# Half of an attention layer's output product as partial products among the differential heads, put back by unit products

**Trace summary.** The page is one execution under the profiler, slowest core; times in us unless marked ns, Lnnn a source line. Parts: engine busy times, 40 slices in busy tenths (PEclk is TensorE's granted clock), DMA queues, the critical chain, the costliest instruction groups (busy, mean ns, idle before and its releaser), DMA issues.

```text
span 3200.8 us, 40435 instructions
## 1 busy us (share of the span) xinstructions
PE 2814.4 (88%) x16443; PEld 1833.8 (57%) x16443; DVE 1329.2 (42%) x2724; ACT 655.8 (20%) x1508; POOL 244.0 (8%) x368
## 2 busy tenths in 40 slices
PE   6996888899888888759888799999998887999998
PEld 3544787454333333324545558888744555588887
DVE  3625454462111111246545347754447443333443
ACT  2133222101011110122321223310123213233100
POOL 0000000001111111112010011100021100100000
PEclk9998999999899999879987599999999975999999
DMA  6112544158999997631101026532221010222220
GB/s 218 53 49 87 183 160 159 55 203 326 421 398 400 414 405 300 257 118 54 40 14 53 27 80 223 211 124 95 69 85 41 27 53 1 79 69 89 99 101 31
DMA packets 146382, 469.88 MB, mean 147 GB/s; under 512 B 15341, under 2 KB 28299, under 8 KB 120087
## 3 DMA queue, kind: packets, MB, share of 16 engines
q1 hardware_dynamic: 126383, 416.29, 34.1%
q0 software_dynamic: 18912, 50.36, 4.2%
q10 hardware_dynamic: 904, 0.66, 0.1%
HBM read 460.90 MB, written 26.28 MB: 152 GB/s over the span
## 4 chain that ended last, share of the span: by engine, by line
PE 46%; DVE 7%; ACT 2%; issue 1%; SPq 0%; DMA 0%; POOL 0%; ACTq 0%; DVEq 0%; POOLq 0%
PE ps_l L2570 38%; PE ps_l L3081 2%; PE ps_l L76 2%; DVE pT_notsel_l L3058 1%; DVE small_l L3056 1%; PE ps_l L3381 1%; PE ps_l L3283 1%; DVE pT_notsel_l L3048 1%; PE ps_l L3163 0%; PE ps_l L159 0%; DVE small_l L3400 0%; ACT work_l L3144 0%; PE ps_l L3290 0%; PE ps_l L3117 0%; DVE pT_notsel_l L2827 0%
## 5 line engine op out<-in xcount | busy, mean ns | idle before, releaser
L2570 PE MATMUL ps_l<-ring_l,hT_l 128*128 128x512 f32 (+3 forms) x1536 | 602.3, 541 | 13.8 <-ACT arena_l L2898 7.3
L2570 PEld LDWEIGHTS ps_l<-ring_l,hT_l 128*128 128x128 f32 x1536 | 301.5, 205 | 242.4 <-issue 200.0
L2091 PE MATMUL ps_m<-w_m,gatheredT_m 128*64 128x512 f32 (+1 forms) x784 | 293.1, 640 | 45.1 <-issue 42.7
L2570 PE MATMUL ps_l<-hT_l,ring_l 128*128 128x256 f32 (+1 forms) x1088 | 262.9, 392 | 6.0 <-ACT hT_l L2754 2.7
L2570 PEld LDWEIGHTS ps_l<-hT_l,ring_l 128*128 128x128 f32 x1088 | 205.0, 190 | 45.8 <-issue 10.1
L2570 PE MATMUL ps_l<-ring_l,arena_l 128*128 128x256 f32 x1024 | 224.3, 379 | 0.7 <-ACT arena_l L168 0.7
L2570 PEld LDWEIGHTS ps_l<-ring_l,arena_l 128*128 128x128 f32 x1024 | 194.4, 190 | 28.0 <-ACT arena_l L168 1.6
L2091 PEld LDWEIGHTS ps_m<-w_m,gatheredT_m 128*64 128x64 f32 (+1 forms) x784 | 103.6, 163 | 170.5 <-issue 168.1
L2204 DVE TENSOR_TENSOR silu_m<-silu_m,ps_m 128x256 f32<-128x256 f32 x42 | 17.7, 422 | 370.4 <-ACT silu_m L2156 370.4
L369 PE MATMUL ps_a<-arena_a,ring_a 128*128 128x512 f32 (+2 forms) x496 | 169.7, 518 | 0.9 <-DVE arena_a L517 0.9
L2091 PE MATMUL ps_m<-hT_m,gatheredT_m 128*64 128x512 f32 (+1 forms) x272 | 134.4, 652 | 18.7 <-issue 18.4
(11 more groups left out here) (586 smaller groups left out, 4091.9 us busy)
## 6 DMA issues: line engine op xcount, KB each, us to landing
ring_l<-in_mlp_w SPq DMA_DIRECT2D x32, 2048.0 KB, 8.2
w_m<-in_exp_w_gate SPq DMA_DIRECT2D x49, 1024.0 KB, 13.8
w_m<-in_exp_w_up SPq DMA_DIRECT2D x49, 1024.0 KB, 17.2
w_m<-in_exp_w_down SPq DMA_DIRECT2D x49, 1024.0 KB, 13.1
ring_a<-in_mod_w SPq DMA_DIRECT2D x12, 2048.0 KB, 8.9
pT_notsel_l<-in_mod_w POOLq DMA_DIRECT2D x24, 1024.0 KB, 5.6
ring_a<-in_w_mod SPq DMA_DIRECT2D x9, 2048.0 KB, 8.8
hT_m<-in_exp_w_gate SPq DMA_DIRECT2D x17, 1024.0 KB
```

The source lines that it names most:

```text
L2091: mm = pe_.matmul(PS[h * rows:(h + 1) * rows, 2, :], hg[s % 2][:, k, h * rows:(h + 1) * rows], gu_w[w][:, k, :, :], start=k == 0, stop=k = ...
L2570: mm = pe_.matmul(out, lhsT, rhs, start=start, stop=stop, **group)
```

**Starting point.**

| what | value |
|---|---|
| median of 3 runs | 3203.52 us |
| profiled execution, its own time | 3202.58 us |
| span of its profile | 3200.8 us |
| TensorE busy (matmuls) | 2814.4 us, 88% of the span |
| VectorE busy | 1329.2 us, 42% |
| ScalarE busy | 655.8 us, 20% |
| GpSimd busy | 244.0 us, 8% |
| TensorE's mean granted clock | 0.923 |
| share of TensorE in the chain that ended last | 46% |

**Computes.**

```python
def hybrid_layer(x, cond, pos, layer_idx, ...):
    ...
    h = rms_norm(x, attn_pre_g) * (1.0 + scale1) + shift1
    proj = h @ w_in
    (a_q, ..., b_q, b_k, b_v, b_g, c_q, c_k, c_v, c_a, c_g, d_q, d_k, d_v) = jnp.split(proj, ...)
    y_a = head_norm(dsa_mixer(...), g_a, False, dt)
    y_b = jax.nn.silu(b_g) * head_norm(retention_mixer(...), g_b, True, dt)
    y_c = jax.nn.silu(c_g) * head_norm(gla_mixer(...), g_c, True, dt)
    y_d = head_norm(diff_mixer(...), g_d, False, dt) * (1.0 - lam_init)
    y = jnp.concatenate([y_a, y_b, y_c, y_d], axis=-1) @ w_out      # each y_* has 256 columns
    x = x + gate1 * rms_norm(y, attn_post_g)
    h = rms_norm(x, mlp_pre_g) * (1.0 + scale2) + shift2
    y = jnp.square(jax.nn.relu(h @ mlp_w1)) @ mlp_w2
    return x + gate2 * rms_norm(y, mlp_post_g)

def diff_mixer(q, k, v, ...):          # 4 heads, 2 score maps each, blocks of 128 queries
    ...
    p = jax.nn.softmax(s, axis=-1)
    w = p[:, :, 0] - lam * p[:, :, 1]
    return jnp.einsum("bhqs,bshd->bqhd", w, v)
```

**Modification.** Mixer c gets three fill products after each level instead of two, so that all 208 projections are issued before mixer d. The blocks of y of mixers a and b (k = 0 to 3) are turned ahead of mixer d, and the half of the output product that needs only them runs as 8 partial products (4 tiles by 2 halves of the columns, 4 products of 512 columns each) in bank 7 inside mixer d: one product before each score, three before the turn of the probabilities, one before the values. ScalarE copies each partial product to SBUF. After mixer d, a product with the unit matrix brings each part back into its output bank, and the second half of the output product is summed on it.

```diff
+        def part_of(t, half):
+            return TB[:, 8 + t, :] if half == 0 else proj[:, t, at(A_K):at(A_K) + 512]
+        def out_parts():
+            w = take()
+            for n, (t, half) in enumerate(PARTS):
+                if n:
+                    pe_.wait_ge(part_ev.sem, part_ev.at(n))
+                for k in range(4):
+                    mm = product(PS[:, 7, :], hT[:, k, t * P:(t + 1) * P], w[:, k, half * 512:(half + 1) * 512], start=k == 0, stop=k == 3)
+                    if k == 3:
+                        mm.then_inc(part_mm.sem, part_mm.up())
+                    yield
+        def part_act(name):
+            while part_ev.n - part_ev.base < part_marks[name]:
+                n = part_ev.n - part_ev.base
+                act_.wait_ge(part_mm.sem, part_mm.at(n + 1))
+                act_.activation(part_of(*PARTS[n]), PS[:, 7, :], ACT.Copy).then_inc(part_ev.sem, part_ev.up())
+        def out_begin_pe(t):
+            for half in range(2):
+                pe_.matmul(PS[:, 2 * t + half, :], ident, part_of(t, half), start=True, stop=False)
+        def out_rest_pe(w, t, ks):
+            for k in ks:
+                for half in range(2):
+                    mm = product(PS[:, 2 * t + half, :], hT[:, 4 + k, t * P:(t + 1) * P], w[:, k, half * 512:(half + 1) * 512],
+                                 start=False, stop=k == 3)
+            if ks[-1] == 3:
+                mm.then_inc(back1.mm.sem, back1.mm.up())
...
                     gla_level_pe(i, lev)
-                    fill(2, 176)
+                    fill(3)
...
-            fill_to(176)
+            fill_to(8 * len(FILL))
             mark("diff")
             pe_.wait_ge(ga_ev.sem, ga_ev.at(UNITS * NT))
             for b in range(4):
                 turn_d_pe(b)
-                fill(1)
+            pe_.wait_ge(f_ev.sem, f_ev.at(len(FILL)))
             pe_.wait_ge(pv_ev.sem, pv_mm.n)
+            for k in range(4):
+                y_turn_pe(k)
+            parts[0], parted[0] = out_parts(), 0
             pe_.wait_ge(turn.copied.sem, turn.turned.n)
-            mark(("diff", 0))
             diff_scores_pe(0)
+            pe_.wait_ge(yturn.copied.sem, yturn.turned.n)
             for i in range(NT):
                 for n in range(4 * i + 1, min(4 * i + 5, 4 * NT)):
-                    fill(2)
-                    mark(("diff", n))
+                    part(1, n)
                     diff_scores_pe(n)
+                part(3, ("probs", i))
                 diff_probs_pe(i)
+                part(1, ("values", i))
                 diff_values_pe(i)
-            fill_to(8 * len(FILL))
-            mark("all")
-            pe_.wait_ge(f_ev.sem, f_ev.at(len(FILL)))
+            part(4 * len(PARTS), "all")
+            pe_.wait_ge(df_exp.sem, df_exp.at(32))
+            pe_.wait_ge(part_ev.sem, part_ev.at(len(PARTS)))
+            out_begin_pe(0)
+            out_begin_pe(1)
             pe_.wait_ge(pv_ev.sem, pv_mm.n)
-            for k in range(6):
+            for k in (4, 5):
                 y_turn_pe(k)
+            pe_.wait_ge(turn.copied.sem, turn.turned.n)
+            out_begin_pe(2)
             pe_.wait_ge(yturn.copied.sem, yturn.turned.n)
-            pe_.wait_ge(df_exp.sem, df_exp.at(32))
             w = take()
-            for t in range(3):
-                for k in range(4):
-                    for half in range(2):
-                        back1.one(hT, w, 0, 1, k, t, half)
+            out_rest_pe(w, 0, (0, 1))
+            out_rest_pe(w, 1, (0, 1))
             for k in (6, 7):
                 y_turn_pe(k)
+            out_rest_pe(w, 2, (0, 1))
             pe_.wait_ge(yturn.copied.sem, yturn.turned.n)
-            for k in range(4):
-                for half in range(2):
-                    back1.one(hT, w, 0, 1, k, 3, half)
-            w = take()
             for t in range(3):
-                back1.tile_pe(hT, w, 1, t)
-            norm2.pe(0)
-            back1.tile_pe(hT, w, 1, 3)
-            norm2.pe(1)
-            norm2.pe(2)
+                out_rest_pe(w, t, (2, 3))
+            out_begin_pe(3)
+            out_rest_pe(w, 3, (0, 1, 2, 3))
+            for t in range(3):
+                norm2.pe(t)
...
             for b in range(4):
                 turn_act(TB[:, 2 + b, :])
+            for k in range(4):
+                y_turn_act(k)
             for i in range(NT):
                 for n in range(4 * i, 4 * i + 4):
-                    fill_act(("diff", n))
+                    if n:
+                        part_act(n)
                     diff_exp_act(n)
+                if i + 1 < NT:
+                    part_act(4 * i + 4)
+                part_act(("probs", i))
                 probs_act(i, pv_mm.at(12 + i))
+                part_act(("values", i))
...
-            for k in range(KD):
+            part_act("all")
+            for k in range(4, KD):
                 y_turn_act(k)
```

More of the change, by code:

```diff
@@ L3694, in mlp_dve, with part @@
             add_dve("21", PAIRS - 1)
+        part_mm, part_ev = sig("part_mm"), sig("part_ev")
+        PARTS = [(t, half) for t in range(NT) for half in range(2)]
+        def part_of(t, half):
[10 more added lines that the diff above has]
+                    yield
+        parts, parted, part_marks = [None], [0], {}
+        def part(n, name=None):
+            for _ in range(min(n, 4 * len(PARTS) - parted[0])):
+                next(parts[0])
+                parted[0] += 1
+            if name is not None:
+                part_marks[name] = parted[0] // 4
+        def part_act(name):
[13 more added lines that the diff above has]
+                mm.then_inc(back1.mm.sem, back1.mm.up())
         DG, PAIRS_IN, W2_FIRST = 4, 4, 19
@@ L4052, in scalar_attention @@
                 turn_act(TB[:, 2 + b, :])
+            for k in range(4):
+                y_turn_act(k)
             for i in range(NT):
                 for n in range(4 * i, 4 * i + 4):
-                    fill_act(("diff", n))
+                    if n:
+                        part_act(n)
                     diff_exp_act(n)
+                if i + 1 < NT:
+                    part_act(4 * i + 4)
+                part_act(("probs", i))
                 probs_act(i, pv_mm.at(12 + i))
+                part_act(("values", i))
                 if i == 2:
-                    fill_act("all")
                     silu_act(C_G, len(FILL))
-            for k in range(KD):
+            part_act("all")
+            for k in range(4, KD):
                 y_turn_act(k)
```

**Forecast.** The prediction took TensorE to bound the stretch. Per layer, +15 (linear attention) - 7 (differential stage) - 21 (end) + 3 (pace and early turns) = -10 us; two layers -20, so 3184 us, range 3148 to 3226.

**After the run.** Run time went down by 2.3%.

The kernel after takes 3132.61 us (median of 4 runs, 3129.44 to 3135.43), the kernel before 3206.53 us in the runs beside it (3201.67 to 3212.16). The ratio is 0.9769, with a 95% interval of 0.9748 to 0.9789: 2.3% faster, some 74 us. The forecast was 3184 us with a range down to 3148, so the direction was right and the gain is over three times the one forecast.

The account below looks back on a forecast made before the run.

Parts of the forecast that it names:

- Projections into the linear-attention stage: Gated-linear-attention stage: 32 projections of 256 columns moved in cost 18 us, about 15 after unfilled levels are used, per layer.
- The clock of the differential stage: Differential stage: full-width bursts restore the clock for about half; output products 44 us, other products about 10 us shorter.
- Idle time filled: Differential stage: output products before the turns of the probabilities fill 13 us of TensorE's idle time per layer.
- The end: End of each layer: 32 products leave, minus 28 us, 8 unit products come in, plus 7: minus 21 us.
- early turns and pace: Faster pace of three tiles' ends and the four early turns give back about 3 us per layer.
- The bound of a full clock: Differential stage: if the clock stays full throughout, the gain is near 50 us.
- The other side: Differential stage: clock stays at half, parts cost 60 us, stage loses 19, time 3236 us; slower given 0.23.

**Why the predicted gain was too small.**

The forecast was 3184 us, with a range of 3148 to 3226; the kernel took 3132.61 us. The main cause of the gain: the 32 output products of each layer cost no time where they were put, because most of TensorE's waits and the half clock in the differential heads' stage went away with them. With nothing to fill (the kernel before with all projections issued ahead of that stage), the stage took 70.0 us in layer one at a granted clock of 0.56; with the 32 products in it as the change places them it took 67.2 us at 0.97. So nearly all that leaves the end of the layer is gained (80.6 to 57.5 us), and the 28 projections that used to make the stage 95.7 us long are paid for once, in the linear-attention stage ahead, which grew by 15.6 us. In the kernel's time, issuing the projections ahead was worth 20 us by itself (3184.8 against 3204.65 us beside it), and the partial products on top of that the other 52.

Point by point, per layer:

- **Projections into the linear-attention stage, forecast +15 us: the sum was right, in part by luck.** Measured +15.6 and +14.5. The forecast was 18 us of products less 3 us for steps that had stood unfilled; the trace shows 12.3 us more busy time, with the clock of that stage rising from 0.81 to 0.89, and 3.4 us more idle time, which the forecast did not have.
- **The clock of the differential stage, forecast as restored for half of it: this step failed.** It was at full nearly throughout, 0.97. The 32 products took 35 us (busy time of their records), not 44, and the stage's other products became about 22 us shorter by the sums of their lines (55.9 to 34.0), not 10. That is 21 of the some 27 us that the forecast lacked. The mechanism was named (bursts of full-width products at the waits), but its size was a guess between two levels, and the rows at hand, which showed each product at either level, could not place it.
- **Idle time filled, forecast 13 us: nearly right.** TensorE's idle time in the stage fell by 14.5 us, from 20.6 to 6.1. What is left is mostly a new wait, 4.6 us, for ScalarE to empty the one bank of the partial products.
- **The end, forecast -21 + 3 = -18 us: about 5 short.** Measured -23.2 and -23.4. The eight unit products took 7.4 us, as forecast. The 3 us set against the gain for early turns and pace did not come: the early turns took the place of four projections (5.2 us before, 5.0 after), and four turns left the end, where the busy time of turns fell from 5.9 to 2.1 us.
- **The bound of a full clock was mis-added.** The forecast said that the gain would be near 50 us if the clock stayed full, a time of some 3154 us and inside its range. Its own prices give 72: 28 us of projections, 13 of idle time and about 20 of faster own products (twice its 10 for half the stage), less 28 for the partial products, make 33; with +15, -21 and +3 that is -36 us per layer and a time of 3132 us, what was measured. Added up so, that case lies below the range's lower end of 3148 us. That it meets the measured time so closely is partly luck, since the end gained 5 us more per layer and the stage 5 less than in this sum.
- **The other side, a clock at half throughout with 3236 us: it did not come.** Even with the products in a worse order, the kernel was faster than before.

In the change the clock holds with work in both kinds of place, at the waits of the stage and between its scores. With the same 32 products only between the scores the stage took 79.0 and 90.5 us in the two layers (clock 0.91 and 0.78) and the kernel 3171.88 us; with all of them at the turns and values and none between the scores, 82.2 us (0.81) and 3164.74 us. The change has both, 67.2 us and 3132.61. The Trainium skill, in "TensorE: Matmul & The Clock Gate", section "What's actually happening", says that "the default state is throttled, and activity releases the throttle". The traces agree in part: with the output products only between the scores, products ran at half clock behind the unfilled waits of 2.18 and 0.69 us, but in the kernel before a stretch of 16 us without a wait stayed at half (shown below).

How far the partial products were needed: the kernel before with its own projections, and ScalarE's copies of them, moved to the same waits, and nothing else changed, took 3156.14 us against 3204.65 beside it. Its stage took 70.1 us with 28 projections in it, as long as with none (70.0), so these too were free where they stood. About two thirds of the gain could be had by place alone. From there to the change, the end falls from 81.3 to 57.5 us and the stage from 70.1 to 67.2, for 14 us paid in linear attention.

**What to carry to other kernels.**

Filler work on TensorE belongs in both kinds of place, where the engine waits and between its small products. Either place alone left stages of 79 to 90 us here where both together gave 67, and two orders of the same 32 products were 39 us apart. Which of the two places counts for more is not shown: one layer was shorter with one of them, the other layer with the other. A stage at half clock should be priced at both levels, with every term added up for each, before a value between them is taken; and a stage's time with nothing to fill (here 70 us) tells whether filler is free in it.

**What the runs showed of the hardware.**

The clock is not settled by the instruction order alone. With the products only between the scores, both layers have the same order, and yet the clock was 0.91 in one and 0.78 in the other, with 64.3 and 75.9 us busy in stages of 79.0 and 90.5 us; in the change it was 0.97 in both.

A TensorE without a wait can still stay at half. In the kernel before, this stretch of the timeline has no idle time ahead of any group, and its products run at half clock:

```profile
1763.53 2.02 PE L2570 MATMUL ps_l<-ring_l,hT_l 128*128 128x256 f32 x4
1765.48 1.66 PE L3381 MATMUL ps_l<-arena_l 32*128 32x384 f32 x4
...
1767.39 2.08 PE L2570 MATMUL ps_l<-ring_l,hT_l 128*128 128x256 f32 x4
...
1779.09 0.54 PE L3384 MATMUL ps_l<-consts_l 1*128 1x64 f32 x4
```

Earlier in the same stage the same kind of order ran at full clock. The level changed at the first two waits, and nothing in the stage brought it back:

```profile
1733.96 1.13 PE L2570 MATMUL ps_l<-ring_l,hT_l 128*128 128x256 f32 x4
1735.02 0.71 PE L3381 MATMUL ps_l<-arena_l 32*128 32x256 f32 x4
...
1737.67 0.66 PE L76 MATMUL ps_l<-consts_l,work_l 128*128 128x128 f32 x4 [1.78 <-DVE work_l L3414]
1739.08 1.97 PE L3081 MATMUL ps_l<-arena_l,pT_notsel_l 128*128 128x64 f32 x8 [0.75 <-ACT pT_notsel_l L3014]
...
1744.27 2.08 PE L2570 MATMUL ps_l<-ring_l,hT_l 128*128 128x256 f32 x4
1746.27 1.23 PE L3381 MATMUL ps_l<-arena_l 32*128 32x256 f32 x4
```

In two variants the clock came back within the stage. With two output products of 512 columns between the scores, in place of two projections of 256 in the same places, a score group of 384 columns went from 1.66 to 0.92 us in layer two. With three projections of 256 columns together before the turn, one before the values and one before each score, it went from 1.66 us ahead of the second tile's turn to 0.92 behind its values. What decides it was not separated further.
